# Sample tile's projections in two tiles' time, and a new order of the merge's weight requests on GpSimd

### Which function is being tuned?

```python
x = x + 0.5 * rms_norm(swiglu_ffn(rms_norm(x, ffn1_norm_pre), ffn1_w_up, ffn1_w_down), ffn1_norm_post)
m, nk, nv, nc, ns = parallel_mixers(rms_norm(x, mix_norm_pre), w_in, ...)
x = x + rms_norm(m, mix_norm_post)
x = x + 0.5 * rms_norm(swiglu_ffn(rms_norm(x, ffn2_norm_pre), ffn2_w_up, ffn2_w_down), ffn2_norm_post)

def parallel_mixers(h, ...):
    qa, ka, va, qkvb, zb, ab, bb, ga, gb = split_columns(h @ w_in)
    oa = sliding-window attention over qa, ka, va          # the sample group also reads a key/value cache
    xb = silu(causal_short_conv(qkvb))                     # width 4
    ob, new_s = gated_delta(xb, g, beta, delta_state)      # chunked scan with a matrix state per head
    ob = rms_norm(ob, dn_out_norm) * silu(zb)
    merged = sigmoid(ga) * (oa @ w_branch_a) + sigmoid(gb) * (ob @ w_branch_b)
    return merged @ w_out, ...
```

### What does the change do?

The sample tile's projection units are laid into the time of two tiles (11 and 12) where it was four (11 to 14), with its `soft` unit last among them. All gate weights and three of the four branch parts are asked for at tile 14's `kkt` step, where it was the sample tile's (two of each) and the sample scan (the rest); they wait for the last projection only, and no longer for the states' loads. In the merge, GpSimd no longer waits ahead of its first sum for the activations' loads and the first two states' stores; the request for `wo` comes after the second sum of the first group and those for three pairs of `wup` after its eighth.

```diff
@@ mixer_plan
-        n = (len(u) + 3) // 4
-        for j in range(4):
+        if gi == 4:
+            u.remove(('soft', 4))
+            u.append(('soft', 4))
+        w = 2 if gi == 4 else 4
+        n = (len(u) + w - 1) // w
+        for j in range(w):
             parts[4 * gi - 5 + j] = u[j * n:(j + 1) * n]
@@ load_merge
     q.wait_ge(*S['dense'].at(NDENSE - 1))
-    for h in range(2):
-        q.wait_ge(*S['state_in%d' % h].at(h))
-    for i in range(2):
+    for i in range(4):
         load_gate(q, k, i)
-        load_branch(q, k, i)
+        if i < 3:
+            load_branch(q, k, i)
@@ pool_sample_scan
-    if h == 1:
-        q.wait_ge(*S['state_in2'].at(2))
-        q.wait_ge(*S['state_in3'].at(3))
-        load_gate(q, k, 2)
-        load_branch(q, k, 2)
-        load_gate(q, k, 3)
@@ pool_merge
     load_branch(q, k, 3)
     q.wait_ge(*S['oln'].at(16))
     q.wait_ge(*S['oz'].at(16))
-    q.wait_ge(*S['oC_in0'].at(0, 1))
-    q.wait_ge(*S['oC_in1'].at(1, 1))
-    q.wait_ge(*S['state_out0'].at(0))
-    q.wait_ge(*S['state_out1'].at(1))
-    e.dma_start(out=k.wo[:, :, :], in_=k.w_o[:, :, :]).then_inc(*S['wo_in'].by())
-    for pair in range(8, 11):
-        load_up(q, k, 2, pair)
+    q.wait_ge(*S['ob'].at(16))
     for gi, tiles in enumerate(MERGE_GROUPS):
         T = len(tiles) * 128
         for c8 in range(8):
             hu = (gi * 8 + c8) * 2
             q.wait_ge(*S['mm'].at(hu + 1))
             if gi == 0 and c8 == 2:
                 q.wait_ge(*S['state_out3'].at(3))
             e.tensor_tensor(out=k.mT[gi % 2][:, c8, 0:T], ...)
+            if gi == 0 and c8 == 1:
+                q.wait_ge(*S['state_out0'].at(0))
+                q.wait_ge(*S['state_out1'].at(1))
+                e.dma_start(out=k.wo[:, :, :], in_=k.w_o[:, :, :]).then_inc(*S['wo_in'].by())
+            if gi == 0 and c8 == 7:
+                q.wait_ge(*S['oC_in1'].at(1, 1))
+                for pair in range(8, 11):
+                    load_up(q, k, 2, pair)
@@ pool_program
-            if p[1] == 'kkt' and p[2] == SAMPLE:
+            if p[1] == 'kkt' and p[2] == 14:
                 load_merge(q, k)
```

### What does the profiler show before the change?

How to read it: one execution, slowest core, us unless ns; L and a number is a source line. 1 busy time by engine, 2 the same in 40 slices (tenths; PEclk the granted TensorE clock), 3 DMA queues, 4 the chain that set the end, 5 groups by cost and what they waited for, 6 DMA issues and landing times.

```text
span 2065.9 us, 38257 instructions; the slowest of 8 cores (2053.5 to 2065.9 us)
## 1 busy us (share of the span) xinstructions
PE 1846.8 (89%) x14163; PEld 1070.5 (52%) x14267; DVE 774.5 (37%) x1413; ACT 803.9 (39%) x1592; POOL 399.2 (19%) x456
## 2 busy tenths in 40 slices
PE   6989989999868789788889876599999999999997
PEld 3444445556325566665657765355444444555553
DVE  2233323332344565465555635233433222222221
ACT  2314233422255466455565543144442123132221
POOL 1010000010121322321323244133342010101001
PEclk9999999999989899899999996799999999999999
DMA  8963040218200001000004019965289320201111
GB/s 162 185 151 97 29 126 28 97 39 171 64 26 25 7 7 32 7 7 15 9 7 46 8 33 197 233 151 174 93 185 196 77 92 21 93 21 72 36 47 41
DMA packets 66012, 160.55 MB, mean 78 GB/s; under 512 B 15395, under 2 KB 33315, under 8 KB 60806
## 3 DMA queue, kind: packets, MB, share of 16 engines
q1 hardware_dynamic: 48886, 107.12, 16.0%
q0 software_dynamic: 16944, 50.97, 15.6%
HBM read 168.37 MB, written 42.65 MB: 102 GB/s over the span
## 4 chain that ended last, share of the span: by engine, by line
PE 75%; issue 6%; DVE 6%; ACT 6%; DMA 3%; POOL 2%; SPq 1%; DVEq 0%; another core or an unknown queue 0%; ACTq 0%; POOLq 0%
PE ps L596 15%; PE ps L599 15%; PE ps L653 11%; PE ps L725 5%; PE ps L1088 5%; PE ps L562 3%; PE ps L1133 3%; PE ps L1095 3%; PE ps L895 2%; PE ps L925 1%; SPq L2353 1%; DMA Xr<-x_p 1%; DVE acc L1597 1%; PE ps L900 1%; PE ps L516 1%
## 5 line engine op out<-in xcount | busy, mean ns | idle before, releaser
L596 PE MATMUL ps<-hT,wup 128*128 128x384 bf16 (+1 forms) x1744 | 361.0, 349 | 14.0 <-DMA wup<-w_up 5.8
L599 PE MATMUL ps<-hT,wup 128*128 128x384 bf16 (+1 forms) x1748 | 360.5, 348 | 0.7
L1532 DVE TENSOR_TENSOR actT<-ps,sg 128x384 bf16<-128x384 f32 (+1 forms) x220 | 134.2, 611 | 479.5 <-PE ps L599 415.2
L1874 POOL TENSOR_TENSOR Xr<-Xr,tmp 128x1024 f32<-128x1024 f32 x51 | 119.8, 2349 | 977.6 <-DVE tmp L1501 942.4
L1199 ACT ACTIVATE sg<-ps 128x384 bf16<-128x384 f32 (+1 forms) x220 | 117.2, 534 | 421.7 <-PE ps L596 415.4
L596 PEld LDWEIGHTS ps<-hT,wup 128*128 128x128 bf16 x1760 | 172.0, 98 | 166.4 <-issue 18.9
L653 PE MATMUL ps<-wdn,actT 128*128 128x512 bf16 x1114 | 248.1, 379 | 10.8 <-DVE actT L1532 9.5
L599 PEld LDWEIGHTS ps<-hT,wup 128*128 128x128 bf16 x1760 | 172.9, 98 | 153.2 <-issue 3.0
L725 PE MATMUL ps<-hB,wfm 128*128 128x512 bf16 (+1 forms) x840 | 183.6, 367 | 18.9 <-ACT acc L1251 7.7
L653 PEld LDWEIGHTS ps<-wdn,actT 128*128 128x128 bf16 x1144 | 110.6, 98 | 140.5 <-issue 11.3
L1182 ACT ACTIVATE junk<-ps 128x512 bf16<-128x512 f32 x102 | 60.9, 597 | 248.1 <-PE ps L653 160.9
(11 more groups left out here) (258 smaller groups left out, 2524.5 us busy)
## 6 DMA issues: line engine op xcount, KB each, us to landing
wup<-w_up POOLq DMA_DIRECT2D x22, 1024.0 KB, 27.1
x_d<-Xr SPq DMA_DIRECT2D x34, 512.0 KB, 4.4
Xr<-x_d SPq DMA_DIRECT2D x34, 512.0 KB, 4.2
Xr<-x_p SPq DMA_DIRECT2D x18, 512.0 KB, 4.5
Xn<-x_d SPq DMA_DIRECT2D x17, 512.0 KB, 5.4
y_p<-Xr SPq DMA_DIRECT2D x16, 512.0 KB, 2.8
Xn<-x_p SPq DMA_DIRECT2D x14, 512.0 KB, 6.2
wdn<-w_down POOLq DMA_DIRECT2D x4, 1536.0 KB, 62.1
```

What stands on the lines that cost most here:

```text
L596: x = e.matmul(bank(k, b, T), lhsT=k.wup[:, j, 0, c, :], rhs=k.hT[:, c, 0:T], start=(c == 0), stop=(c == 7))
L599: x = e.matmul(bank(k, b + 1, T), lhsT=k.wup[:, j, 1, c, :], rhs=k.hT[:, c, 0:T], start=(c == 0), stop=(c == 7))
L1532: e.tensor_tensor(out=k.actT[:, j, 0:T], in0=bank(k, (i % 3) * 2 + 1, T), in1=k.sg[i % 2][:, 0:T], op=ALU.mult).then_inc(*S['actT'].by(w, ...
L1874: e.tensor_tensor(out=k.Xs4[s], in0=k.Xs4[s], in1=normed(k, ph, n), op=ALU.add).then_inc(*S['x_add'].by(ph, n))
```

### How fast was the old version?

| what | value |
|---|---|
| median of three runs | 2065.47 us (2062.49 to 2186.78) |
| the profiled execution's own time | 2067.5 us |
| its span on the slowest core (core 0) | 2065.9 us |
| spans of the 8 cores | 2053.5 to 2065.9 us |
| mean granted TensorE clock of the cores | 0.950 to 0.952 |
| PE busy | 1846.8 us (89%) |
| DVE, ACT, POOL busy | 774.5, 803.9, 399.2 us |
| PE's share of the chain that ended last | 75% |

### What was expected?

Between sample scan and merge, the prediction saw a serial chain through the last states, then one TensorE stop, as the bound. Its terms, 17 + 4 - 3 = 18 us gained, gave 2047 us, range 2034 to 2064 us.

### Faster or slower?

Run time went down by 0.62%.

The changed kernel takes 2054.07 us (median of six runs, 2051.65 to 2104.6). Its ratio to the kernel before is 0.9938, with a 95% interval of 0.9927 to 0.995: it is 0.6% faster, or 12.8 us of 2065.47 us. The profiled execution took 2051.65 us, and its slowest core (core 5) has a span of 2050.1 us.

A forecast was written before the change was run, and what follows sets the result against it.

The forecast's parts named there:

- a stop of TensorE at the start of the merge: Start of the merge: GpSimd's first sum waits for obC, TensorE idles 20.4 us; about 3 us stay, 17 are gained.
- the third term: Mixer: tiles 13 and 14 lose their filler and tiles 11 and 12 get longer, a loss of 3 us.
- The second term: Scan of the sample tile: states that arrive early give about 4 us.
- strongest way to the other side: Tiles 13, 14: half clock for longer; third sum held some 12 us; 8 gained, 15 lost, about 2072 us; no chance given.

### Why the prediction missed the loss, and where it was lucky

The prediction was 2047 us, 18 us faster: 17 us from a stop of TensorE at the start of the merge, 4 us from the scan of the sample tile, and 3 us lost in the mixer. The kernel became 12.8 us faster by the ratio of 0.9938 (0.9927 to 0.995). The direction held, and 2054.07 us lies in the range of 2034 to 2064 us. The step that failed is the third term: the loss in the mixer was put at 3 us and measured 7.5 us. The second term, 4 us against 3.6 us measured, had the right size for a wrong reason.

**The main cause of the gain: TensorE's stop ahead of the merge's first sums is gone.** The prediction said that GpSimd's first sum stands behind a wait for the load of obC (the scan's output, which the merge reads) and keeps TensorE idle for 20.4 us, and that 17 us of it can be had. Measured, the stop is gone on all cores, and the time from the first gate product to the first output product fell from 59.1 to 40.9 us: 18.2 us. The 20.4 us was the slowest core's number; on the others the stop was 14.1 to 19.3 us, with a median of 16.8 us over all eight. So some 1.4 us of the 18.2 us are not the stop; where they come from was not traced.

**It took two parts of the change, which the prediction did not price apart.** One part is the new order of waits in GpSimd's merge. The other is that the merge's weights are asked for early, which needs the sample tile's projections in two tiles' time, as the weights wait for the last projection. The prediction expected the last state's store, the next thing that GpSimd waits for, to land early enough only on an emptier queue. With the new order alone, this stretch took 53.4 us, since GpSimd then waited 20.7 us for that store on core 0, and the kernel gained 0.34% (ratio 0.9966). With the early weights and the old order it took 55.1 us, since the wait for obC stayed (18.0 to 21.0 us over the cores, 21.3 to 27.6 us before), and the kernel was 0.24% slower. Together: 40.9 us. Both waits are for DMA, and how long the store takes follows what else the DMA engines carry: it landed 20.7 us after its issue before the change and 5.8 us after it (medians of four, on the slowest core of each), and on core 5 it landed in 17.0 us with the projections moved but the weights late, and in 5.7 us once the weights were early too. The Trainium skill, page "DMA: Bandwidth & Descriptors", section "Queues, rings and completion order", says that each DMA engine takes packets in turn from all queue rows that have work. By that rule GpSimd's weights and SyncE's stores share the engines. The trace agrees that they share them: with the weights gone, the engines' busy share in the scan of the sample tile fell from 0.92 to 0.37 on core 0, and a store's issue on SyncE from 13.49 us at most to 0.37 us. That they take turns by packets no run here shows.

**The scan of the sample tile: the size was right by luck.** The prediction put 4 us on states that arrive early, and the stretch fell by 3.6 us (65.2 to 61.6 us). But before the change only one core of eight waited for a state's load at all (5.1 us on core 0). With the early weights and the old merge order, states arrived early and the DMA engines were as empty as in the whole change (share 0.36), and core 0 still took 65.5 us at a clock of 0.59; before the change it was 65.9 us at that clock (core 2, share 0.90). With the weights late and four units moved to the last tile's time, the stretch took 59.1 us at a share of 0.91, with a wait of 5.6 us for a state on core 0, at a clock of 0.79. So early states were worth some 0.4 us at equal clock, and what goes with the length is the granted clock: 0.59 to 0.65 over the cores before the change and 0.65 to 0.74 after it. The time is gained while TensorE is busy with the same matmuls (46.5 us on core 2 before, 41.1 us on core 0 after), and its idle time did not fall (19.4 and 20.4 us). Why this stretch is granted more of the clock was not found.

**The loss in the mixer was 7.5 us, not 3.** The prediction took the clock of 0.74 in tiles 13 and 14 as a hint and guessed 3 us for the sample tile's projection work (its units) that is taken from there and laid into tiles 11 and 12. It never asked how many units a tile holds for nothing. Each tile was measured from the start of its decay step on GpSimd to that of the next. The two steps that received the units grew by 6.8 and 13.2 us, 20.0 us in all, and the two that lost them shrank by 6.8 and 5.4 us, 12.2 us in all. (The medians of the single steps differ by 7.8 us, those of the whole by 7.5 us.) With this part of the change alone the mixer grew by 6.9 us, so it is not the early weights that do it. The floor goes with the small return: with no units, a step still takes 24.6 us, and the one before it has 9 us more of GpSimd work in its chain. On the receiving side, the units bring work to other engines as well. In the second of the two steps that received units, the inputs of the scan's product `Nn` were ready, but VectorE first summed for the units' convolutions and started `Nn` 4.2 us late, and TensorE waited 3.2 us for it. Over these two thick steps its waits for `Nn` rose from 2.2 to 8.0 us, and those for a softmax from 1.2 to 3.9 us (core 2).

**The clock was part of it, as the prediction's strongest way to the other side had it.** That way had TensorE at half the clock for longer, a stop of 12 us left and 2072 us. No stop was left. But on core 2 nearly the same matmuls kept TensorE busy 4.7 us longer, and only 2.9 us are added idle time; the clock was 0.92 where it had been 1.00 in the second thick step, and 0.80 where it had been 0.89 in the first step without units. In the thick step TensorE had wider gaps (7.6 us idle against 3.4); in the other it had not (5.3 us against 11.8), so the gaps within a step do not foretell its clock. These fractions are means of a clock that has two levels, 1.2 and 2.4 GHz. The Trainium skill, page "TensorE: Matmul & The Clock Gate", section "What's actually happening", tells that the clock is gated by how busy TensorE has lately been. The thick step fits that and the step after it does not by its own gaps; no run here separates the gaps from the clock.

**What stays open.** How the 7.5 us divide between too many units, units in the wrong place and the clock was not settled. Taking four units with 7 us of matmuls out of the two thick tiles and laying them in the last one made the thick steps 6 us longer, not shorter, with new waits for late inputs (4.1 us for one set of squares, 5.4 us for one softmax) and a clock of 0.82, and the mixer as a whole 10.2 us longer. So with the same units, their places can move more time than the whole loss. Whether the units could have been laid in two or three tiles at a smaller loss was not tried.

### What carries over to other kernels?

When an engine stops at the end of a row of waits, list every wait behind the one that the profile names, with the time at which each would end by itself; here taking the first away gained 6 us in the stretch, and taking both away 18 us. Before filler work is moved, find what one step costs with none and with the filler that it has. Here it was 24.6 us bare, 28 to 30 us with a quarter of the filler and 36 to 41 us with half, in steps without the extra GpSimd work of the sample tile's queries; the second portion cost more than the first. Place and clock changed along with the amount, so these are not prices of the amount alone. Filler that looks like TensorE's work may bring work to another engine's queue: list for each unit what it adds on every engine, and what of the chain stands behind that. Before a gain is put down to a load that arrives earlier, count the cores on which anything waits for that load, and compare stretches at the same granted clock.

### What did the runs show of the hardware?

A DMA issue on SyncE is not of one price. The same store of 1 MB took 0.37 us to issue with room on the DMA engines (share 0.49 from the first state store to the last, core 5 of the changed kernel) and up to 13.49 us with the engines full (share 1.03 in that time, core 0 of the kernel before), and SyncE went on to its next issue only after it. On full engines a small transfer was slow too: in the chain of the changed kernel a store of 128 KB, issued right behind one of 1 MB, took 10.38 us (share 1.03) and a load of 384 KB 19.13 us (share 0.96), while six stores of 128 KB had a median of 2.5 us. The scan of the sample tile, some 510 matmuls in turns with VectorE, ScalarE and GpSimd, took 65.3 to 65.9 us at a mean granted clock of 0.59, 63.1 to 63.5 us at 0.64 to 0.65 and 59.0 to 59.6 us at 0.71 to 0.79, with DMA shares of under 0.4 and of 0.88 and more at each of the three. Within one execution of one program, cores differ: with the merge's order alone, the stop was 0.7 us on core 2 and 9.1 to 13.1 us on the other seven.
